# One transformer kernel: the first projection in another column order, with eight attention heads as steps between its halves

## What was changed

The column chunks of `w_in` run in another order, so that queries, keys and values of heads 0 to 3 are complete after three chunks, queries and keys of heads 4 to 7 after five, their values after seven. `w_in`, `w_q_b` and `w_kv_b` are one sequence of 74 halves (numbered g); everything that stood between and behind them is a step of some half: a head starts its scores behind half 30, 33, 36, 39, 53, 56, 59 or 62, and its maximum, exponentials, combination, transposes, values and squares follow 3 to 12 halves later. Scores go to the banks `sc`, values to `tp`. The reciprocal of the first softmax multiplies the output of a head (256 x 128) in place of its probabilities (256 x 256), sums of squares are accumulated by ACT instead of reduced by DVE, and ACT alone drains the chunks of `w_in`. The 32 macs of this part stay 32, but now up to four stand in a chunk. `h_hi`, `h_lo` and other tiles move in SBUF. Below, lines of the listing above that the change takes away are left out, except for the weight transfers.

```diff
+FIRST = (("w_in", 0), ("w_in", 1024), ("w_in", 2048), ("w_in", 512), ("w_in", 1536), ("w_in", 3072), ("w_in", 2560),
+         ("w_in", 3584), ("w_q_b", 0), ("w_q_b", 512), ("w_q_b", 1024), ("w_kv_b", 0), ("w_kv_b", 512), ("w_kv_b", 1024),
+         ("w_kv_b", 1536))
+FIRST_MACS = ((0, 2), (0, 1, 2, 3), (0, 1, 2, 3), (0, 1, 2, 3), (0, 1, 2, 3), (0, 1, 2, 3), (0, 2), (1,)) + 7 * ((0,),)
+FIRST_TILES = {"w_in": KD, "w_q_b": 4, "w_kv_b": 2}
+HEAD_AT = (30, 33, 36, 39, 53, 56, 59, 62)
@@ SBUF places @@
+        o_tok = proj[:, :, 0:DIFF_W]
+        kv_tok = proj[:, :, DIFF_W:DIFF_W + D]
+        pdT = [place(f"pdT{b}", [P, 2, T], F32, (22, 24, 59, 61)[b]) for b in range(4)]
@@ SP, the weight transfers @@
-            weights(A["w_in"][0], 8, KD, uniform=6, widths={7: IN1 - 7 * CW}, macs=2)
-            gate_bias(GATE_M, 1)
-            ada_loads(HEADS + 1)
-            weights(A["w_q_b"][0], 3, 4, uniform=0, macs=1)
-            weights(A["w_kv_b"][0], 4, 2, uniform=0, macs=1)
+            for nth in range(len(FIRST)):
+                if nth == 1:
+                    gate_bias(GATE_M, 1)
+                name, col, width, nk = first_part(nth)
+                for q in range(-(-nk // 4)):
+                    L, k = At(n.load + first_load[nth, q]), min(4, nk - 4 * q)
+                    src = A[name][0][CW * q:CW * q + P * k, col:col + width].rearrange("(k p) n -> p k n", p=P)
+                    ring(L, raw[:, L.slot(RING), 0:k, 0:width], src, lo_done,
+                         At(n.half + first_half[nth] + min(2 * q + 2, nk // 2)))
+                    if (nth, q) in first_mac:
+                        ada(At(macs_so_far), At(n.load + first_mac[nth, q]))
+                        macs_so_far += 1
@@ ScalarE @@
+            def latent_squares(lo, width, col, nth):
+                act.wait_ge(acc_free[nth % 2], 2 * (nth // 2) + 2)
+                for t in range(NT):
+                    last = nc.scalar.activation(unread_l[:, 0:width], proj[:, t, lo:lo + width], ACT.Square,
+                                                accum_out=sums[:, col + t:col + t + 1])
+                    link(last)
+                act.sem_inc(S("lat_squares"), 1)
...
+            def head_step(g):
+
+                h = head_at(g, 4)
+                if h is not None:
+                    act.wait_ge(S("diff_max"), h + 1)
                     for c in range(2):
                         for t in range(NT):
+                            k = 4 * h + 2 * c + t
+                            last = nc.scalar.activation(pd[h % 2][:, c, t, :], sc[c][:, t * T:(t + 1) * T], ACT.Exp,
                                                         bias=mxs[:, k:k + 1], accum_out=sums[:, k:k + 1])
                     last.then_inc(S("diff_exp"), 1)
+                h = head_at(g, 8)
+                    bank, free = tp_wait(act, At(use + TURN_USE[h]))
                     if h >= 2:
...
+            def first_step(g):
+
+                if g < 8:
+                    first_mix(g)
+                elif g in (12, 20, 28, 36, 44, 52, 60):
+                    drained((g - 12) // 8)
...
+                elif g == 55:
+                    act.wait_ge(S("lat_var"), 1)
+                    nc.scalar.activation(stat[:, 4:6], stat[:, 0:2], ACT.Sqrt).then_inc(S("lat_std"), 1)
+                    head_std(0)
+                elif g == 59:
+                    latent_hi(17, 0, "g_q_a")
+                elif g == 65:
+                    drained(7)
+                elif g == 66:
+                    latent_squares(LAT0 + Q_LORA, KV_LORA, 34, 7)
+                elif g in (67, 69, 71):
+                    drained(8 + (g - 67) // 2, range(1))
+                    if g == 67:
+                        act.wait_ge(S("lat_var"), 2)
...
+            for nth in range(len(FIRST)):
+                name, col, width, nk = first_part(nth)
+                for j in range(nk // 2):
+                    g = first_half[nth] + j
+                    h, L = At(n.half + g), At(n.load + first_load[nth, j // 2])
+                    hi, lo, src = half_places(h, L, j % 2, 2, width)
...
@@ VectorE @@
+            def latent_scaled(k, lo, width):
+                dve.wait_ge(S("lat_std"), k + 1)
+                link(V.reciprocal(stat[:, 8 + 2 * k:10 + 2 * k], stat[:, 4 + 2 * k:6 + 2 * k]))
                 for t in range(NT):
+                                           stat[:, 8 + 2 * k + t:9 + 2 * k + t], None, ALU.mult)
+                last.then_inc(S("lat_normed"), 1)
+
...
+            def head_step(g):
+
+                h = head_at(g, 3)
+                if h is not None:
+                    dve.wait_ge(S("diff_scores"), h + 1)
+                    for c in range(2):
+                        last = V.tensor_reduce(mxs[:, 4 * h + 2 * c:4 * h + 2 * c + 2],
+                                               sc[c][:].rearrange("p (t k) -> p t k", t=NT), AX, ALU.max, negate=True)
+                    last.then_inc(S("diff_max"), 1)
+                h = head_at(g, 6)
+                if h is not None:
+                    dve.wait_ge(S("diff_exp"), h + 1)
+                    r = rcp[:, 4 * h + 2:4 * h + 4]
                     link(V.reciprocal(rcp[:, 4 * h:4 * h + 4], sums[:, 4 * h:4 * h + 4]))
+                    link(V.tensor_scalar(r, r, lamb[:, 5:6], None, ALU.mult))
+                    link(V.tensor_tensor(r, r, sums[:, 4 * h:4 * h + 2], ALU.mult))
                     q = pd[h % 2]
                     for t in range(NT):
+                        last = V.scalar_tensor_tensor(q[:, 0, t, :], q[:, 1, t, :], r[:, t:t + 1], q[:, 0, t, :],
+                                                      ALU.mult, ALU.add)
+                    last.then_inc(S("diff_probs"), 1)
+                h = head_at(g, 11)
+                if h is not None:
+                    bank, free = tp_wait(dve, At(use + VALUE_USE[h]))
                     for t in range(NT):
+                        last = V.tensor_scalar(o_tok[:, t, h * P:(h + 1) * P], bank[:, t * P:(t + 1) * P],
+                                               rcp[:, 4 * h + t:4 * h + t + 1], None, ALU.mult)
+                    last.then_inc(free, 1)
+                    at = At(use + VALUE_USE[h])
+                    dve.wait_ge(free, at.round(2).val(1))
+                    dve.sem_inc(S("diff_o"), 1)
+
+            def first_step(g):
+
+                if g < 8:
+                    first_mix(g)
+                elif g == 8:
+                    positions()
+                elif g in (9, 10):
+                    angles(g - 9)
+                    if g == 10:
+                        dve.sem_inc(S("angles_reduced"), 1)
+                elif g == 11:
+                    lambdas(3)
+                elif g == 15:
+                    lambdas(7)
+                elif g in (16, 22, 38, 46):
+                    if g == 16:
+                        dve.wait_ge(S("rope_tables"), 1)
+                    rope_part({16: 0, 22: 1, 38: 3, 46: 4}[g])
+                elif g == 52:
+                    head_variance(0)
+                elif g == 54:
+                    latent_variance(0, Q_LORA)
+                elif g == 56:
+                    latent_scaled(0, LAT0, Q_LORA)
+                elif g == 57:
+                    mod_column(3, use + 16)
+                    head_scaled(0)
+                elif g in (60, 61):
+                    latent_lo(g - 43, 2 * (g - 60), "g_q_a", g - 59)
+                elif g == 66:
+                    latent_variance(1, KV_LORA)
+                elif g in (67, 69, 71):
+                    if g == 67:
+                        latent_scaled(1, LAT0 + Q_LORA, KV_LORA)
+                    drained(8 + (g - 67) // 2)
+                elif g == 68:
+                    rope(proj[:, :, IN1 - ROPE_M:IN1].rearrange("p t (h d) -> p t h d", h=1), ROPE_M // 2, cosm, sinm, 1, rtk)
+                    dve.sem_inc(S("mla_roped"), 1)
+                elif g == 70:
+                    latent_lo(24, 4, "g_kv_a", 3)
+                elif g in (72, 73):
+                    drained(g - 61)
+                head_step(g)
+
+            for nth in range(len(FIRST)):
+                name, col, width, nk = first_part(nth)
+                for j in range(nk // 2):
+                    g = first_half[nth] + j
+                    h, L = At(n.half + g), At(n.load + first_load[nth, j // 2])
+                    hi, lo, src = half_places(h, L, j % 2, 2, width)
+                    split_lo(dve, h, lo, src, hi)
+                    first_step(g)
+                    if (j % 2 == 1 or nk == 2) and (nth, j // 2) in first_mac:
+                        mac(At(macs_so_far), At(n.load + first_mac[nth, j // 2]))
+                        macs_so_far += 1
+            first_use = use
+            for nth in (8, 9, 10):
+                dve.wait_ge(acc_free[nth % 2], 2 * (nth // 2) + 2)
             rope(q_tok[:].rearrange("p t (h d) -> p t h d", d=QH)[:, :, :, P:QH], ROPE_M // 2, cosm, sinm, HEADS, rt2)
+            dve.sem_inc(S("mla_roped"), 1)
```

(183 more changed lines are left out.)

295 lines of the change are left out of this document (103 added, 192 removed).

## The computation

```python
mod = silu_c @ w_ada[l] + b_ada[l]          # 2048 x 12288, six groups of 2048 columns
h = modulate(rmsnorm(x, g_norm_mix[l]), shift_m, scale_m)
proj = h @ w_in[l]                          # 2048 x 3904
dq, dk, dv, q_lat, kv_lat, k_pe = jnp.split(proj, IN_SPLITS, axis=-1)
dq = partial_rope(...); dk = partial_rope(...)      # 8 heads, 2 parts of 64; rotates 16 of 64
# differential attention, per head: two softmaxes of 256 x 256
p = jax.nn.softmax(jnp.einsum('bqhcd,bkhcd->bhcqk', dq * scale, dk), axis=-1)
o_diff = jnp.einsum('bhqk,bkhe->bqhe', p[:, :, 0] - lam * p[:, :, 1], dv)
o_diff = rmsnorm(o_diff, g_diff_sub[l]) * (1.0 - lambda_init)
q  = rmsnorm(q_lat, g_q_a[l]) @ w_q_b[l]            # 512 x 1536
kv = rmsnorm(kv_lat, g_kv_a[l]) @ w_kv_b[l]         # 256 x 2048
k_rope = apply_rope(k_pe, cos_m, sin_m)
o_mla = mla_attention(q_nope, q_rope, k_nope, k_rope, v_mla)
mix = jnp.concatenate([o_diff, o_mla], axis=-1) @ w_out[l]
```

## Where the time went without the edit

| | |
|---|---|
| time, median of 3 runs | 2770.86 us (2767.34 to 2771.53) |
| the profiled execution: its own time | 2769.39 us |
| its span in the profile | 2767.7 us |
| PE busy | 2603.1 us (94%) |
| DVE busy | 1650.3 us (60%) |
| ACT busy | 1202.9 us (43%) |
| 16 DMA engines, mean rate | 205 GB/s |
| share of PE in the chain that ended last | 91% |

### Its profile

How to read it: one execution, slowest core, us unless ns; L and a number is a source line. 1 busy time by engine, 2 the same in 40 slices (tenths; PEclk the granted TensorE clock), 3 DMA queues, 4 the chain that set the end, 5 groups by cost and what they waited for, 6 DMA issues and landing times.

```text
span 2767.7 us, 30697 instructions
## 1 busy us (share of the span) xinstructions
PE 2603.1 (94%) x11981; PEld 2157.9 (78%) x11981; DVE 1650.3 (60%) x1805; ACT 1202.9 (43%) x1579; POOL 10.8 (0%) x62
## 2 busy tenths in 40 slices
PE   1699578899999999999999999999999999999999
PEld 1588466678888888888888888888888888888887
DVE  7777878667645555555565685555555555445554
ACT  1344434444443344444444565454454443344443
POOL 0000000000000000000000000000000000000000
PEclk9999789999999999999999999999999999999999
DMA  9888357657755555555655485345555555555554
GB/s 400 298 296 284 123 210 269 250 197 277 266 184 197 185 187 190 198 183 184 197 182 167 155 257 166 126 139 195 176 191 184 195 182 198 192 188 194 184 194 141
DMA packets 254815, 566.07 MB, mean 205 GB/s; under 512 B 9968, under 2 KB 25069, under 8 KB 242157
## 3 DMA queue, kind: packets, MB, share of 16 engines
q1 hardware_dynamic: 252164, 562.87, 59.9%
q10 hardware_dynamic: 2538, 1.65, 0.2%
HBM read 562.39 MB, written 2.10 MB: 204 GB/s over the span
## 4 chain that ended last, share of the span: by engine, by line
PE 91%; DVE 6%; DMA 2%; issue 1%; ACT 1%; ACTq 0%; DVEq 0%
PE acc L440 84%; DVE acc_ada L1448 3%; PE tp L464 3%; DMA w_raw<-in_w_ada_dram 1%; PE sc L2798 1%; DVE w_lo L399 0%; PE sc L2890 0%; PE sc L2891 0%; DVE mxs L1730 0%; PE sc L2907 0%; PE sc L2466 0%; ACT w_hi L394 0%; DMA rowsA<-in_g_norm_mix_dram 0%; DVE pd L1721 0%; PE tp L2611 0%
## 5 line engine op out<-in xcount | busy, mean ns | idle before, releaser
L399 DVE TENSOR_TENSOR w_lo<-w_raw,w_hi 128x1024 fp32r<-128x1024 f32 (+2 forms) x878 | 1052.5, 1217 | 599.1 <-ACT w_hi L394 592.0
L394 ACT ACTIVATE w_hi<-w_raw 128x1024 fp32r<-128x1024 f32 (+2 forms) x878 | 911.9, 1054 | 861.0 <-PE acc L440 826.1
L440 PE MATMUL acc<-w_hi,h_hi 128*128 128x512 f32 (+2 forms) x2272 | 710.8, 394 | 8.4 <-DVE h_lo L1542 5.4
L440 PE MATMUL acc<-w_lo,h_hi 128*128 128x512 f32 (+2 forms) x2272 | 700.4, 390 | 0.0
L440 PE MATMUL acc<-w_hi,h_lo 128*128 128x512 f32 (+2 forms) x2272 | 700.0, 389 | 0.0
L440 PEld LDWEIGHTS acc<-w_lo,h_hi 128*128 128x128 f32 x2272 | 428.1, 189 | 88.6
L440 PEld LDWEIGHTS acc<-w_hi,h_lo 128*128 128x128 f32 x2272 | 428.0, 189 | 88.4
L440 PEld LDWEIGHTS acc<-w_hi,h_hi 128*128 128x128 f32 x2272 | 419.3, 189 | 89.7 <-DVE h_lo L1542 6.3
L440 PE MATMUL acc<-w_hi,f_hi 128*128 128x512 f32 x864 | 268.7, 392 | 0.0
L440 PE MATMUL acc<-w_hi,f_lo 128*128 128x512 f32 x864 | 266.2, 389 | 0.0
L440 PE MATMUL acc<-w_lo,f_hi 128*128 128x512 f32 x864 | 266.1, 389 | 0.0
(11 more groups left out here) (431 smaller groups left out, 1705.1 us busy)
## 6 DMA issues: line engine op xcount, KB each, us to landing
w_raw<-in_w_ff_dram SPq DMA_DIRECT2D x128, 1024.0 KB, 5.3
w_raw<-in_w_in_dram SPq DMA_DIRECT2D x108, 1024.0 KB, 5.0
w_raw<-in_w_ada_dram SPq DMA_DIRECT2D x96, 1024.0 KB, 5.5
w_raw<-in_w_ffn_gate_dram SPq DMA_DIRECT2D x44, 1024.0 KB, 5.1
w_raw<-in_w_ffn_up_dram SPq DMA_DIRECT2D x44, 1024.0 KB, 5.1
w_raw<-in_w_ffn_down_dram SPq DMA_DIRECT2D x44, 1024.0 KB, 5.0
w_raw<-in_w_out_dram SPq DMA_DIRECT2D x32, 1024.0 KB, 5.0
w_raw<-in_w_up_fox_dram SPq DMA_DIRECT2D x8, 1024.0 KB, 5.0
```

The lines of the kernel that those rows point to most:

```text
L394: nc.scalar.activation(dst, src, ACT.Copy).then_inc(hi_done, 1)
L399: nc.vector.tensor_tensor(dst, src, hi.bitcast(F32), ALU.subtract).then_inc(lo_done, 1)
L440: last = nc.tensor.matmul(acc[b][:, t, 0:width], st[:, kt, t * P:(t + 1) * P], w[:, slot, kt - 2 * j, 0:width], start=(kt == 0 and n == 0) ...
```

## Forecast, written ahead of the run

TensorE was taken to set the end: 62 us removed, less 5 us of closing waits, is 57; less 17 us of stalls on VectorE, 40 saved, 2771 - 40 = 2731 us, range 2714 to 2752.

## On the chip

| | before | after |
|---|---|---|
| time, median | 2771.20 us (4 runs) | 2737.92 us (4 runs) |
| the profiled execution: its own time | 2769.39 us | 2736.53 us |
| its span | 2767.7 us | 2734.8 us |
| PE busy | 2603.1 us | 2591.3 us (95%) |
| DVE busy | 1650.3 us | 1637.2 us (60%) |

The account below looks back on a forecast made before the run.

Parts of the forecast that it names:

- TensorE is starved behind `w_in`, 87 busy of 132 us, at a low clock: End of `w_in` to second attention, 278.5 to 410.5 us: TensorE busy 87 of 132 us, clocks 0.75, 0.84, 0.89.
- At full clock the moved work shrinks from 87 to 70 us: Work behind `w_in`: 70 us at full clock, all low clock counted as lost speed; this removes 62 of 132 us.
- Stalls of 5 us early and 4 us in the heads: Projections with interleaved heads: of 17 us of stalls given back to VectorE, 5 early and 4 in the heads.
- 8 us of stalls at the end: Behind half 63: seven macs, ten splits, second latent norm, two heads, copies; about 40 us VectorE against 34 TensorE, 8 stalled.
- 5 us of waits in the closing transposes: Closing transposes before the second attention: they still alternate with their copies, so 5 us of waits stay, leaving 57 us saved.
- Nothing moves later: From the second attention to the end: the prediction states no term for this part.
- The feared way to the slow side: VectorE behind from the first four-mac chunk: heads cost 8 x 5 us, macs and tail 25: 2779 us; slower: 0.03.
- about 90% busy in a stretch of 225 us: From `w_in` to second attention: VectorE's 215 us of work, some 12 us lighter, must fit 282 - 57 = 225 us.

Follow-up runs that it names:

- second profile: The changed kernel measured and profiled once more with no edit: 2736.49 us, ratio 0.9872 to the kernel before.

## Afterwards

### Why the prediction was right in direction and 7 us too hopeful

The forecast was 2731 us, 40 us less than before, in the range of 2714 to 2752; measured were 2738 us, 33 us less. **The main cause of the gain is that TensorE now has projection products to do while a head's chain runs through VectorE and ScalarE.** Between the start of the steady part of `w_in` and the second attention its idle time fell from 44.9 to 20.9 us, and its busy time from 237.2 to 224.8 us as its mean granted clock there rose from 0.90 to 0.94. With the heads left behind `w_in`, but their macs (VectorE's multiply-and-adds on `w_ada`) moved away and their normalisation made cheaper as in the change, the kernel still took 2765.2 us, 6.6 less than before (0.9976, against 0.9883 for the whole change): some 26 of the 33 us are the interleaving and the small moves between engines that come with it, which no run separated from it. In that kernel TensorE stood still for 22.7 us in the 65.1 us of norms and heads while VectorE was busy for only 37, which speaks for the interleaving and not for the lighter VectorE.

Point by point:

- *TensorE is starved behind `w_in`, 87 busy of 132 us, at a low clock.* Right. What starved it in the heads were two limits close together: VectorE, busy for 33.8 of 34.7 us with the macs in the loop, and right behind it the chain of links from VectorE to ScalarE and back. With the macs taken out of the head loop VectorE was busy for 21.2 of 32.1 us, but a head still took 5.3 instead of 5.8 us, and the kernel took 2768.8 us, not clearly less than before (0.9992, 0.9983 to 1.0002).
- *At full clock the moved work shrinks from 87 to 70 us.* **This is the step that was mis-sized.** It took all of the low clock as regained, 17 us; the busy time fell by 12.4. Behind `w_in` TensorE still stands still for 14.6 of 50.5 us and is granted 0.85 there and 0.77 in the closing transposes. In 20 us near the end of `w_in`, among the last heads, it is granted 0.84; a kernel with the same macs there, and tiny ones only behind `w_in`, was granted 1.00 in them, with the same 17.4 us busy.
- *Stalls of 5 us early and 4 us in the heads.* Too large: TensorE stood still for 4.4 us in this part (178.2 busy of 182.6). With 31 of the 32 macs cut to 8 columns, the way from the start of `w_in` to the last head's scores had 0.5 us of idle time instead of 5.4, and took 197.9 instead of 205.9 us; 3.1 of these 8 us are busy time, which went with the granted clock: with the same full macs at clock 1.00 it was 196.8 us, against 200.5 in the changed kernel and 197.4 with tiny macs.
- *8 us of stalls at the end, because seven macs, ten splits, a latent norm and two heads meet on VectorE.* Right in kind, too small: 14.6 us of idle TensorE. With those seven macs cut to 8 columns the time was 2725.8 us (0.9841), and with five of them moved into the last two chunks of `w_in` it was 2726.4 us (0.9842). So about 10 us (8 to 12, by ratios and medians) of the change's possible gain were lost to where these macs stand. In the traces of the second of these kernels 7.9 us of them are behind the last head's scores, 1.2 are given back in `w_in`, and 2.3 come later, by the clock. A part of the 14.6 us isn't theirs: with tiny macs TensorE still waited there 3.2 us for the low part of the second latent, 1.9 us for the last head's probabilities and 1.6 us for the rotated keys.
- *5 us of waits in the closing transposes.* 2.0 us were measured. Idle time in all was forecast as 22 us (9 + 8 + 5) and measured as 20.9 (4.4 + 14.6 + 2.0, rounded): that the errors of the three terms cancelled was luck.
- *Nothing moves later.* This was put at nothing without being said. From the second attention to the end the kernel takes 2.7 us longer than before (2359.9 against 2357.2 us), with the same idle time: 20 to 80 us behind its start TensorE is granted 0.94 (0.97 in another execution) instead of 1.00, at 52 of 60 us busy in each. With the five macs moved ahead the clock there is 1.00 and the way to the end 2357.6 us. What decides between the two levels there stays open.

The sum in the trace: 24.0 us of idle time and 12.4 of busy time are 36.4; less 2.7 lost later it is 33.7, the difference of the spans (2767.7 and 2734.0 us). The feared way to the slow side, VectorE so far behind that each head stops TensorE, did not come: the eight waits for a head's probabilities were 20.5 us; three are left, of 5.0 us, 4.0 of them one wait behind `w_in`. VectorE was forecast to be about 90% busy in a stretch of 225 us, ahead of the stalls; it is busy for 199 of 245.7 us, 81%.

On the clock, the Trainium skill, page "TensorE: Matmul & The Clock Gate", Part 1, says that the gate has two levels, half and full rate, and that activity releases the throttle. The trace agrees in part: `w_in` of before, without an idle gap, is granted 1.00, and its norms and heads, with TensorE idle for 32 of 74 us, 0.75 on average. But the busy share of a stretch alone doesn't settle it here: at 52 of 60 us busy the same part of the second attention was granted 1.00 in one kernel and 0.94 in another, and at 17.4 of 20 us the end of `w_in` 0.84 and 1.00.

### What to carry to other kernels

When a small attention runs as a chain through three engines, a lighter link can gain little, since the next wait in the chain comes up (0.5 us a head for 2.3 us of mac here); independent products between the links gain idle time and a part of the clock. Ask then which in-order engine has to serve both streams at the end of the overlap, and put deferrable work (here the macs) where that engine still has a buffer ahead of TensorE, not in the last short chunks: that single line was worth about 10 us more. In an estimate, don't count a low clock as wholly regained while stretches with gaps remain.

### What the runs showed of the hardware

- Transfers: with `w_ada` alone (rows of 8 KB) the queue moved 424 GB/s at a share of 1.02 (30 to 60 us of before); with half of the loads from `w_in` (rows of 2 KB) a share of 1.00 was only 352 GB/s (160 to 200 us of after). The Trainium skill, page "DMA: Bandwidth & Descriptors", Bandwidth, gives 341 GB/s for a transfer of 1 MB and 425 for 16 MB, issued from GpSimd with one core streaming. In this case the loads of 1 MB are issued from SP, one behind the other; the first row, at 424, is as high as the figure for 16 MB, and the second near that for 1 MB. Whether the shorter rows or the mix make the second row slower wasn't separated.
- In one profiled execution of the changed kernel the same opening loads ran at 377 instead of 398 GB/s (60 to 100 us), and `w_in` began 3.6 us later, ahead of all that the change reorders; the second one didn't show it. A difference of 3 us between two profiles needs a look at where the change's own stretch begins.
- TensorE's granted clock can differ for one piece of code at one busy share. From 20 to 80 us behind the start of the second attention, busy for 52 of 60 us in every kernel, it was 1.00 in the kernel before and in the two with the last seven macs moved or cut (236, 237 and 236 products), and 0.94 in the second profile of the changed kernel and in the two with heads behind `w_in` and macs moved (226 products). With it the way from there to the end went from 2357.2 to 2357.6 us up to 2359.7 to 2359.9 us.
- The switch of ScalarE's function table in the second latent norm, in the chain of the changed kernel (second profile), is 1.28 us, and the square root follows at once:

```profile
317.67 0.50 issue
318.17 1.28 ACT L965
319.46 0.21 ACT stat L965
```
